# The order of loads and stores in a decoder trunk: x, gate weights, short-convolution weights and folded attention weights

**Profile.** The page is one execution under the profiler, slowest core; times in us unless marked ns, Lnnn a source line. Parts: engine busy times, 40 slices in busy tenths (PEclk is TensorE's granted clock), DMA queues, the critical chain, the costliest instruction groups (busy, mean ns, idle before and its releaser), DMA issues.

```text
span 3350.2 us, 49575 instructions; the slowest of 8 cores (3329.0 to 3350.2 us)
## 1 busy us (share of the span) xinstructions
PE 3179.5 (95%) x15949; PEld 1512.2 (45%) x16242; DVE 1745.0 (52%) x2835; ACT 1317.6 (39%) x2565; POOL 553.5 (17%) x828
## 2 busy tenths in 40 slices
PE   6779999999999999999998999999998999999998
PEld 3435544444444444444444444444444444444443
DVE  6555427753466533674355742476346653267433
ACT  4445312653136421473224731266322652046421
POOL 1311101310022100320003200032001310032000
PEclk9999999999999999999999999999999999999999
DMA  7955754644675434645568343455457644464442
GB/s 190 174 134 102 150 108 110 143 84 78 158 200 140 81 72 87 141 101 88 111 165 220 74 87 65 98 141 108 78 130 197 166 80 74 76 142 109 77 76 63
DMA packets 222569, 391.75 MB, mean 117 GB/s; under 512 B 111088, under 2 KB 124784, under 8 KB 222320
## 3 DMA queue, kind: packets, MB, share of 16 engines
q0 software_dynamic: 57600, 209.74, 35.5%
q1 hardware_dynamic: 164176, 177.78, 17.6%
q10 hardware_dynamic: 544, 1.05, 0.1%
HBM read 545.81 MB, written 52.43 MB: 179 GB/s over the span
## 4 chain that ended last, share of the span: by engine, by line
PE 84%; DMA 8%; DVE 3%; ACT 2%; issue 2%; POOL 0%; DVEq 0%; SPq 0%; ACTq 0%; POOLq 0%
PE ps L424 50%; PE ps L732 24%; PE ps L639 5%; DMA arena<-wts 4%; PE ps L672 2%; DMA arena<-xT 2%; DMA yscr<-arena 1%; DVE arena L1088 1%; ACT arena L873 1%; PE ps L653 1%; DVE arena L1083 1%; DMA waq<-arena 1%; PE ps L521 1%; DMA arena<-yscr 1%; PE ps L451 0%
## 5 line engine op out<-in xcount | busy, mean ns | idle before, releaser
L424 PE MATMUL ps<-arena 128*128 128x512 bf16 x8098 | 1815.4, 381 | 51.2 <-DMA arena<-wts 40.1
L424 PEld LDWEIGHTS ps<-arena 128*128 128x128 bf16 x8256 | 807.8, 98 | 1018.0 <-issue 70.8
L732 PE MATMUL ps<-arena 128*128 128x512 bf16 x4013 | 885.8, 380 | 4.2
L1375 DVE TENSOR_TENSOR arena<-arena 128x512 bf16<-128x512 f32 x512 | 354.3, 692 | 519.4 <-ACT arena L984 519.4
L732 PEld LDWEIGHTS ps<-arena 128*128 128x128 bf16 x4096 | 401.5, 98 | 485.5 <-issue 4.3
L984 ACT ACTIVATE arena<-ps 128x512 f32<-128x512 f32 x512 | 305.5, 597 | 570.8 <-PE ps L424 562.5
L802 ACT ACTIVATE arena<-arena 128x512 bf16<-128x512 f32 x392 | 236.1, 620 | 669.6 <-DVE arena L1403 665.6
L1507 POOL DMA_DIRECT2D arena<-wts x400 | 215.2, 542 | 1706.9 <-PE ps L424 938.7
L1083 DVE TENSOR_TENSOR arena<-arena 128x512 f32<-128x512 f32 x392 | 266.9, 689 | 153.5 <-ACT arena L802 144.4
L1401 DVE TENSOR_TENSOR arena<-ps,arena 128x512 f32<-128x512 f32 x128 | 88.4, 691 | 431.3 <-PE ps L732 431.2
L1315 DVE TENSOR_TENSOR arena<-arena,ps 128x512 f32<-128x512 f32 x256 | 172.0, 685 | 151.3 <-PE ps L672 87.7
(11 more groups left out here) (92 smaller groups left out, 1698.9 us busy)
## 6 DMA issues: line engine op xcount, KB each, us to landing
arena<-wts POOLq DMA_DIRECT2D x400, 512.0 KB, 7.3
arena<-xT SPq DMA_DIRECT2D x78, 512.0 KB, 7.5
arena<-wbf SPq DMA_DIRECT2D x60, 480.0 KB, 5.6
arena<-waq SPq DMA_DIRECT2D x32, 512.0 KB, 7.0
arena<-wvw SPq DMA_DIRECT2D x32, 512.0 KB, 7.8
outT<-arena SPq DMA_DIRECT2D x32, 512.0 KB, 3.3
wbf<-arena SPq DMA_DIRECT2D x20, 480.0 KB, 4.4
gscr<-arena SPq DMA_DIRECT2D x16, 512.0 KB, 5.1
```

The lines of the kernel that those rows point to most:

```text
L424: ins = e.matmul(ps, lhsT=w3[:, k, jj * 128:(jj + 1) * 128], rhs=rhs(k), start=(k == 0), stop=(k == 7))
L732: ins = e.matmul(ps, lhsT=wk(p, 128)[:, k % 16, :], rhs=part(hid, k, s), start=(k == 0), stop=(k == 31))
L1375: e.tensor_tensor(out=part(hid, cc * 4 + j, s), in0=t.full, in1=t.full, op=ALU.mult).then_inc(hidd.hit(*key), 1)
```

**Old kernel.**

- time, median of 3 runs: 3350.84 us (3346.71 to 3356.3)
- the profiled execution's own time: 3352.01 us
- its span, slowest of 8 cores: 3350.2 us (fastest core 3329.0 us)
- granted TensorE clock, mean of that core: 0.987

**Task.**

```python
def mixer_block(u, w_in, conv_a_w, conv_b_w, conv_b_bias, ln_b_g, ln_b_b, w_out):
    z = jnp.einsum("bsd,de->bse", u, w_in)
    b_a, c_a, h_a, v_b, g_b = jnp.split(z, [D_A, 2 * D_A, 3 * D_A, 3 * D_A + D_B], axis=-1)
    y_a = b_a * causal_dwconv(c_a * h_a, conv_a_w)              # 3 taps
    glu = v_b * jax.nn.sigmoid(g_b)
    cb = causal_dwconv(glu, conv_b_w) + conv_b_bias             # 31 taps
    y_b = jax.nn.silu(layer_norm(cb, ln_b_g, ln_b_b))
    return jnp.einsum("bse,ed->bsd", jnp.concatenate([y_a, y_b], axis=-1), w_out)
...
    h = x
    for l in range(DEPTH):                                      # DEPTH 2
        u = rms_norm(h, norm_mix_g[l])
        h = h + mixer_block(u, ...)
        q_in = rms_norm(h, norm_x_g[l])
        m = rms_norm(mem, norm_mem_g[l])
        h = h + memory_cross_attention(q_in, m, w_q[l], w_kv[l], w_xo[l])   # 4 heads, 256 memory tokens
        h = h + sqrelu_mlp(rms_norm(h, norm_ffn_g[l]), w_up[l], w_down[l])  # width 4096
    return rms_norm(h, final_g)
```

**Modification.**

- The tile of C's second half moves in the ring from behind the 11 bands to behind the sixth band (not in pass 0). On TensorE the second half runs C, C, H, sums of the norm, H, where it ran C, H, C, sums, H.
- At the start, the weight tiles 0 and 1 wait for x pieces 0 and 1, and the second half of x and most of the taps are loaded once the four pieces of the first half have landed.
- The folded weights of layer 0 are stored by ScalarE's queue right after its own copies, where SyncE stored them later in its order; the folded query weights have another layout in HBM, whose contiguous pieces are 2 KB long, where they were 512 bytes. VectorE's last steps after the convolution come after the folding of keys, and ScalarE's scaling of the memory for layer 1 too.
- x is staged in four buffers, where it was two. It is loaded into h during the gates and the first taps, where it came after the last bands; in passes from the third on, bands 6 and 7 are loaded with 8 to 10 after the second load of `glc`.

```diff
@@ -140,12 +140,13 @@
         seq += [("f", w + C_G), ("f", w + C_V), ("f", w + C_G + 1), ("f", w + C_V + 1), ("f", w + C_C), ("f", w + C_H)]
-        seq += [("b", b + W_CONV + i) for i in range(NCV)]
+        bands = [("b", b + W_CONV + i) for i in range(NCV)]
+        seq += bands if n == 0 else bands[:6] + [("f", w + C_C + 1)] + bands[6:]
         if n == 0:
                 seq += [("f", C_K + hd)] + (key_part(0, hd - 1) if hd else [])
-            seq += key_part(0, 3)
-        seq += [("f", w + C_C + 1), ("f", w + C_H + 1), ("f", w + C_B), ("f", w + C_B + 1)]
+            seq += key_part(0, 3) + [("f", w + C_C + 1)]
+        seq += [("f", w + C_H + 1), ("f", w + C_B), ("f", w + C_B + 1)]
         if n == 0:
...
@@ -260,7 +261,8 @@
         ycat = alloc(8 * TT, BF16, TT)
-        U1 = max(off[0], U0 + 32 * TT * 2)
+        U1 = max(off[0], U0 + 32 * TT * 2 + 2 * TT * 4)
+        xst += [Buf(arena, U0 + 32 * TT * 2 + i * TT * 4, TT, F32, T) for i in range(2)]
         off[0] = glu.off
...
@@ -494,20 +496,36 @@
 
-            def taps(n, jp):
+            def taps_first(n, sc):
                 l = n % nlayers
-                sc, sh = take("f", l * NW_L + C_C + jp), take("f", l * NW_L + C_H + jp)
+                sh = take("f", l * NW_L + C_H)
                 for s in range(NS):
                     for jj in range(2):
-                        in_group("C", n, sc, jj, s, 2 * jp + jj)
-                        if (jp, s, jj) == (1, 0, 1):
-                            norm_sum(n)
-                        in_group("H", n, sh, jj, s, 2 * jp + jj)
-                free((sc, sh), ("H", n, 1, 2 * jp + 1))
+                        in_group("C", n, sc, jj, s, jj)
+                        in_group("H", n, sh, jj, s, jj)
+                free((sc, sh), ("H", n, 1, 1))
+            def taps_second(n, sc):
+                l = n % nlayers
+                sh = take("f", l * NW_L + C_H + 1)
+                in_group("C", n, sc, 0, 0, 2)
+                in_group("C", n, sc, 1, 0, 3)
+                in_group("H", n, sh, 0, 0, 2)
+                norm_sum(n)
+                in_group("H", n, sh, 1, 0, 3)
+                for jj in range(2):
+                    in_group("C", n, sc, jj, 1, 2 + jj)
+                    in_group("H", n, sh, jj, 1, 2 + jj)
+                free((sc,), ("C", n, 1, 3))
+                free((sh,), ("H", n, 1, 3))
 
                 l = n % nlayers
-                ps_ = [take("b", l * NWB_L + W_CONV + i) for i in range(NCV)]
+                ps_, sc = [], None
+                for i in range(NCV):
+                    if n and i == 6:
+                        sc = take("f", l * NW_L + C_C + 1)
+                    ps_.append(take("b", l * NWB_L + W_CONV + i))
                 for g in range(NG):
...
@@ -528,6 +546,7 @@
                         free((p,), key)
+                return sc
 
...
@@ -636,7 +655,7 @@
                         wait_xg(n, "S", s, k)
-                        ins = e.matmul(ps, lhsT=xg.full[:, k * TT + t0:k * TT + t0 + 128], rhs=wk(p, 512)[:, k % 4, :],
+                        ins = e.matmul(ps, lhsT=xg.full[:, k * TT + t0:k * TT + t0 + 128], rhs=slots[p % RING].full[:, 0:2048].rearrange("p (g k c) -> p k g c", g=2, k=4)[:, k % 4],
                                        start=(k == 0), stop=(k == 7))
...
@@ -754,14 +773,15 @@
                 gates(n)
-                taps(n, 0)
+                taps_first(n, take("f", n % nlayers * NW_L + C_C))
                 if n == 0:
                     bias_mean()
-                conv(n)
+                sc = conv(n)
                 if n == 0:
                     fold_keys()
-                taps(n, 1)
+                    sc = take("f", C_C + 1)
+                taps_second(n, sc)
                 gate_b(n)
...
@@ -769,6 +789,31 @@
             chan(NP - 1, "fin", 1, accb[1])
+        def store(q, cid):
+            i = store_at[("s", cid)]
+            if i >= 4:
+                q.wait_ge(st[i % 4], *store_order[i - 4])
+            slot = slots[place_of[("s", cid)][0] % RING].full
+            l, hd = cid[0], cid[2]
+            if cid[1] == "A":
+                out = waq[l * 2 + hd // 2].rearrange("p (kh g r) -> p kh g r", kh=2, g=2)[:, :, hd % 2, :]
+                src = slot[:, 0:2048].rearrange("p (kh r) -> p kh r", kh=2)
+            else:
+                out = wvw[l].rearrange("p (i r) -> p i r", r=2048)[:, :, hd * 512:(hd + 1) * 512]
+                src = slot[:, 0:2048].rearrange("p (i r) -> p i r", r=512)
+            q.e.dma_start(out=out, in_=src).then_inc(st[i % 4].hit("s", cid), 16)
+        def keep_a(q, l, hd):
+            q.wait_ge(fea, "Qa", l, hd, 2)
+            q.wait_ge(fed, "Qd", l, hd, 3)
+            store(q, (l, "A", hd))
+        def keep_w(q, l, hd):
+            q.wait_ge(fea, "Va", l, hd, 1)
+            q.wait_ge(fed, "Vd", l, hd, 1)
+            store(q, (l, "W", hd))
 
...
@@ -908,6 +953,8 @@
                     e.activation(out=o, in_=i_, func=AF.Copy).then_inc(fea.hit(*key), 1)
+                if l == 0:
+                    keep_a(q, l, hd)
 
...
@@ -938,7 +987,7 @@
                         scaled("O", s, i, vb + V_X, "S")
-                        catch_up(2 if s == 0 else 1)
+                        catch_up(0 if i == 7 else 1)
                     elif kind == "S":
...
@@ -1002,13 +1051,14 @@
                     if nxt_tile and d < 8:
-                        q.wait_ge(xs[d % 2], n + 1, d)
+                        q.wait_ge(xs[d % 4], n + 1, d)
                         for s_ in range(NS):
-                            square(n, "N", s_, d, xst[d % 2].c(s_), RA[s_])
-
-            q.wait_ge(ini, "dummy")
+                            square(n, "N", s_, d, xst[d % 4].c(s_), RA[s_])
             for i in (1, 3):
                 e.dma_start(out=h[0].r3(2 * i, 2 * i + 2), in_=xT3[:, 2 * i:2 * i + 2, 0:T]).then_inc(xa[i].hit(0), 16)
+            q.wait_ge(ini, "dummy")
+            touch(AF.Ln)
             q.wait_ge(vld, 0)
...
@@ -1036,10 +1086,10 @@
                 if n == 0:
+                    fold_keys()
                     for l in range(1, nlayers):
                             mem_scaled(l, c)
-                    fold_keys()
                 taps_second(n)
...
@@ -1199,6 +1249,8 @@
                 e.tensor_copy(out=gluh[n % nlayers].r3(0, NG), in_=glc.r3(0, NG, CW, CW + HM)).then_inc(gh.hit(n, 1), 1)
+            def conv_tail(n):
                 older_taps(n, 1, 0)
...
@@ -1483,8 +1536,8 @@
                     slot_free(q, p)
-                elif p >= 2:
-                    for i in range(4 if p < 4 else 8):
+                else:
+                    for i in range(2 if p < 2 else 4 if p < 4 else 8):
                         q.wait_ge(xa[i], 0)
...
@@ -1563,12 +1601,13 @@
             def conv(n):
-                for c in range(2, 4):
-                    upto(n, W_CONV + c - 1, "b")
+                last = 5 if n else NCV - 1
+                for c in range(1, 3):
+                    upto(n, W_CONV + c, "b")
                 for b in range(1, 6):
                     add_sq(n, b)
-                    upto(n, W_CONV + b + 2, "b")
-                upto(n, W_CONV + NCV - 1, "b")
+                    upto(n, W_CONV + min(b + 2, last), "b")
+                upto(n, W_CONV + last, "b")
 
...
@@ -1690,16 +1729,18 @@
                 c = i % 8
-                if i >= 10:
+                if i >= 12:
                     for s in range(NS):
-                        q.wait_ge(xgm, n + 1, s, c - 2)
+                        q.wait_ge(xgm, n + 1, s, i - 12)
+                elif i >= 4:
+                    for s in range(NS):
+                        q.wait_ge(sqd, n, "N", s, i - 4)
                 elif i >= 2:
-                    for s in range(NS):
-                        q.wait_ge(sqd, n, "N", s, (i - 2))
+                    q.wait_ge(full, "O", n, 1, 7)
                 elif n > nlayers:
                     for s in range(NS):
-                        q.wait_ge(xgm, n + 1 - nlayers, s, 6 + i)
-                e.dma_start(out=xst[c % 2].full, in_=xT3[:, c, t0:t0 + TT]).then_inc(xs[c % 2].hit(n + 1, i), 16)
+                        q.wait_ge(xgm, n + 1 - nlayers, s, 4 + i)
+                e.dma_start(out=xst[i % 4].full, in_=xT3[:, c, t0:t0 + TT]).then_inc(xs[i % 4].hit(n + 1, i), 16)
 
...
@@ -1742,9 +1773,11 @@
                 e.dma_start(out=h[0].r3(2 * i, 2 * i + 2), in_=xT3[:, 2 * i:2 * i + 2, 0:T]).then_inc(xa[i].hit(0), 16)
-            e.dma_start(out=tapt.full[:, 2 * GS * TAPS:], in_=ctaps[0][:, 2 * GS * TAPS:]).then_inc(tld[1].hit(0), 16)
+            for i in range(4):
+                q.wait_ge(xa[i], 0)
             for i in range(4):
                 e.dma_start(out=h[1].r3(2 * i, 2 * i + 2), in_=xT3[:, 2 * i:2 * i + 2, T:2 * T]).then_inc(xa[4 + i].hit(0), 16)
+            e.dma_start(out=tapt.full[:, 2 * GS * TAPS:], in_=ctaps[0][:, 2 * GS * TAPS:]).then_inc(tld[1].hit(0), 16)
             e.dma_start(out=cstf.full, in_=cst).then_inc(cld.hit(0), 16)
...
```

(33 more changed lines are left out.)

**Outcome.** Slower: a run takes 2.4% more time than it did.

The changed kernel takes 3443.8 us (median), the kernel before 3353.6 us in the same comparison: ratio 1.024, 95% interval 1.017 to 1.031. Disturbed executions, in which one die runs at a lower clock, are left out of every ratio here, and of one trace in which die 0 was disturbed only the cores of the other die are read. The ratio makes the change 80 us, with an interval of 57 to 104 us; the two medians are 90 us apart. The forecast was 3306 us.

The account below looks back on a forecast made before the run. TensorE was taken to bound the kernel, busy 3179.5 of 3350.2 us. The terms 6 + 12 + 20 + 3 + 8 + 2 - 6 made 45 us less, so 3306 us, with a range of 3286 to 3332.

Parts of the forecast that it names:

- Bands behind x and one slot later cost 6 us: Convolution loads: bands 6 to 10 queue behind 2 MB of x in three passes, 9 and 10 one slot later; 6 us lost.
- strong form: Bands land late in the convolution, 10 us in each of six passes; fold gains nothing; 3366 us; slower 0.03.
- C and H waits give 20 us: Steady passes, second-half C and H tiles after the convolution: 20 of the 30 us of matmul waits for weights go.
- 2 us less at yscr: Steady passes: waits for yscr (7.9 us) lose perhaps 2 us, as the x reload is gone from there.
- The opening gives 6 us: Start: staged first half of x lands some 8 us sooner, second half just in time; 6 us less.
- The fold gives 12 us: Folding in the first pass: 2 KB pieces and ScalarE's immediate issue take back 12 of 40 us of TensorE idle time.
- The next x gives 8 us: Steady passes, the sum over the next x: with four buffers 8 of its 12.1 us of waits go.
- The clock gives 3 us: Steady passes: 3 us less from slower clock after pauses, counted beside the C and H waits.

**Why the prediction was wrong.**

I forecast 45 us less, 3306 us; it became 3444 us against 3354, 90 us more (80 us by the ratio of 1.024). **The main cause is that bands 6 to 10 of the 31-tap convolution arrive late in passes 2 to 7.** TensorE's wait for them went from 0.3 to 88.7 us on the slowest core, and from 0.3 to 72.4 in the median of the cores, where all waits from 430 us on grew by 63 us. With two things put back alone, the reload of x behind the bands and C's second tile with the bands at their old places in the ring and in the order of issue, the kernel took 3330 us, ratio 0.993 (0.991 to 0.995), and the median wait for bands was 4 us.

- **"Bands behind x and one slot later cost 6 us": the step that failed, mis-sized.** It was named, priced at 6 us, and measured 88.7 us. Its strong form (10 us in each of six passes) stood in the prediction as the way to a slower kernel, with a chance of 0.03. Such a price fits bands that land in the 5.6 us of their median before. At this moment SyncE's queue held 2 MB of x ahead, GpSimd's queue had weight loads of its own, the DMA share was 1.02, and bands took 25.3 us. Without x ahead, in the next pass of the same trace, the same loads took 8.5 us. The Trainium skill, "DMA: Bandwidth & Descriptors", in its section on queues, rings and completion order, says that SyncE's loads share one row of rings whose descriptors each DMA engine takes in order, and that an engine goes round between the rows that have work. By that rule a band waits for all of x and, meanwhile, shares with the weights; the trace agrees, with 25.3 us for a band behind x against 8.5 without it.
- **The rest of the late bands is the price of C's tile.** It sits ahead of band 6, so all five of bands 6 to 10, and not only 9 and 10 as the prediction had it, take the slot that the band behind them had: band 7 that of C's first tile, freed only by the first taps, just before the convolution. The change therefore issued bands 6 to 10 behind the second load of glc. With x put back alone the ratio was still 1.0136 and the median core waited 29 us for bands; with band 6 issued early on top, 1.0096 and 17 us, so the order of issue has a part in this; the part of the slots is argued from their order and from one pass of that trace.
- **"C and H waits give 20 us": right, and given back.** They fell from 30.2 to 2.1 us, 28 us (median of the cores 22). But C's tile now holds its slot from before the convolution to its own last group, and GpSimd fills in order. So it now stops ahead of the tile that needs this slot, the second of the output weights, and goes on only after its other work behind the convolution. GpSimd's timeline of the kernel before, then of the changed one, in the same part of pass 3:

```profile
1385.30 0.57 POOL L1507 DMA_DIRECT2D arena<-wts  x1
1387.11 0.57 POOL L1507 DMA_DIRECT2D arena<-wts  x1
```

```profile
1421.82 0.57 POOL L1560 DMA_DIRECT2D arena<-wts  x1
1455.66 1.64 POOL L1560 DMA_DIRECT2D arena<-wts  x3
```

  In both, the first line is the first tile of the output weights; the second is the next tile (before) or the other three (changed). These begin 33.8 us behind the first, where it was 1.8 us, and so beside the exchange of y. Waits for yscr, the HBM tensor through which y is exchanged, rose from 7.9 to 23.8 us (median of the cores 12.3 to 26.7), and were 0 to 5.4 us on the slowest core of the three changed kernels with C's tile at its old place, and 22.7 to 25.0 us in the four with it ahead. The prediction had 2 us less at yscr: wrong in sign. That C's place makes them is shown; whether by those late loads or because TensorE comes sooner to the output groups is not separated. With C's place undone alone (x and taps as changed) the kernel took 3378 us by its ratio of 1.0065, 59 us less; with x's place alone undone 3402 us, 35 us less; together 105 us less. So C's place with what follows from it costs more than x ahead of the bands.
- **"The opening gives 6 us": wrong in sign.** The prediction had the staged first half of x land 8 us sooner and the rest follow. It did land 6 us sooner, at 14.8 us. I had seen the taps as a load that leaves the way, and not that VectorE builds band 2 from them ahead of norming x. They landed at 42.6 us, and the gates began 13.5 us later than before. With the taps ahead of the second half of x the gates began at 30.8 us (median of the cores 28.1, and 32.0 before the change). In the traces this brought the end of the first output groups forward by 10 to 11 us; by the ratios it was worth 14 us with the bands mended (0.9928 to 0.9885, with intervals that only just part) and 6 us without, within the noise.
- **"The fold gives 12 us": at most 4 us.** The stretch from the first convolution to the first output groups took 4 us less on the slowest core of each trace, and under 2 us less in the median of the cores (112.8 to 111.1). The pieces of the query store went from 512 bytes to 2 KB and its issue from SyncE to ScalarE, and the median landing of the four stores from 11.8 to 14.5 us: no gain from larger pieces shows. Neither was changed alone. The same page of the Trainium skill names 512 B as the least transfer for line rate, in its section on specifications; both layouts meet that, and the trace agrees as far as it goes, as the store got no faster.
- **"The next x gives 8 us": right on the slowest core,** 12.1 to 4.8 us of waits, but 8.1 to 4.8 in the median of the cores. That the four buffers did it was not tested alone.
- **"The clock gives 3 us": wrong in sign.** Each long pause at a band is followed by matmuls at half clock (granted 0.50, the level of 1.2 GHz, after 20.9 us of idle time), so busy time grew by 18.0 us for the same work, 16.0 of it in the convolution's own matmuls. These took 90.1 us, where the kernel before has this line:

```profile
L521 PE MATMUL ps<-arena 128*128 128x128 bf16 x1280 | 74.1, 219 | 1.3 <-issue 0.8 <-DMA arena<-wbf 0.3
```

- **Not in the prediction:** TensorE's wait for VectorE at the token sums fell from 14.0 to 0.4 us. The diff has ScalarE square the last residual one or two steps sooner there; that link was not tested.

With x, the bands, C's tile and the taps in their safe order, the rest of the change (early first half of x, four staging buffers, the stores by ScalarE, the order of the taps) made 3318 us, ratio 0.9885, 38 us faster than before. That this lies within the range forecast for the whole is in part luck. C's tile moved ahead, counted with 20 us, is not in it, and the token sums, which I had not counted, are. Nor did the opening and the fold give their 18 us: in the two kernels with the taps ahead the first output groups ended at 200.0 and 201.0 us in the median of the cores, and before the change at 199.1. The gain came later. From 430 us on the median core waited 34 us, not 64: 12 us less at the token sums, 10 less for yscr, 6 less for C and H tiles and 3 less for the next x, with 4 more for bands.

**What to carry to other kernels.**

Before a load is moved ahead in a queue, list what stands behind it there, when that is needed, and how full the DMA engines are at that moment; a median landing time of the run is no price for it. In a ring of slots one tile moved forward shifts each tile that it passes to a slot that is freed later, and holds its own slot longer: work out the release of each. And look at what an engine does in order before the step that you hurry: a load that seems to leave the way may be its first need.

**What the runs showed of the hardware.**

- A 480 KB load took 6.3 us in the median of the run and 25.3 us issued behind 2 MB on the same queue, with the DMA engines at a share of 1.02; the same five loads at the same point of the next pass, with nothing of x ahead, took 8.5 us.
- With 520 KB behind 2 MB at the start, the landing took 24.0 us.
- A 512 KB store to HBM in 2 KB pieces, issued by ScalarE, took 14.5 us, and in 512-byte pieces, issued by SyncE, 11.8 us, where the DMA engines were 0.8 to 1.0 busy (slowest core of each; medians of the cores 14.2 and 10.8 us).
- After 20.9 us without a matmul, 15 matmuls of 128 columns took 1.76 us, and 1.00 us after a pause of 1.1 us. They took 1.76 us also after a pause of 3.2 us that followed three pauses of 0.2 to 1.4 us.
